# Squares of query and key in the gated-delta stage: summed per token by ScalarE on the turned tiles

## The chip, the cores and the metric

One core of one Trainium2 chip runs the whole kernel in one launch. The metric is the device time of a launch in microseconds (us). The engines are named as in the profile: PE (matmuls), PEld (its weight loads), DVE (VectorE), ACT (ScalarE), POOL (GpSimd) and SP (which issues the weight transfers).

## What is computed

The reference is two networks of two layers each, for 512 tokens of width 1024. Each layer of the first network has a gated-delta branch, a differential-attention branch and a merge; each layer of the second has three kinds of attention and a feed-forward part. The change touches only the gated-delta branch, eight heads of width 128 in each of two layers. There the query and key of a token are divided by their length before a chunked recurrence runs over the tokens, forward and backward:

```python
def l2norm(x):
    return x * lax.rsqrt(jnp.sum(x * x, axis=-1, keepdims=True) + EPS)
...
    qkv = jax.nn.silu(short_conv(jnp.concatenate([q, k, v], axis=-1), conv_w))
    q, k, v = jnp.split(qkv, (GDN_QK, 2 * GDN_QK), axis=-1)
    ...
    q = l2norm(heads(q, GDN_DK))
    k = l2norm(heads(k, GDN_DK))
    v = heads(v, GDN_DV)
```

The sum of squares of every token's query and key is what the change computes in another way.

## The kernel before

The stage is `delta_phase`. The order of the work is written out by hand: each engine has its own list, and semaphores tie the lists together. A head's query and key lie with the 128 channels on the partitions and the 512 tokens along the row (`q`, `kk`), four chunks of 128 tokens. The loop over heads is `core(i, p, first, ahead)`, one version for each engine; `cores` (L880) calls it for heads 0 to 7. In each layer there are eight heads, and while head i runs, the engines prepare head i+1 and the weights of head i+2 (`ahead` is 2 for heads 0 to 5, 1 for head 6 and 0 for head 7).

The end of a head is the part the change touches. It is the last round (s = 3) of the recurrence over the four chunks:

- ACT scales two small products (L1261). Then it squares the next head's query and key into the tiles that held the convolution (`square`, L1178 to L1180, two instructions of 128x512), copies the turned key from a PSUM bank to `tmk` (`copy_k`, L1194 to L1198), copies the first projection tile of head i+2 into `pad` (`pad_copy`, L1166) and makes the high part of the weights (`st.high(act, i + 2, 1)`, L235).
- PE turns the next head's key into bank XB after round s = 2 (`turn_k`, L987). After round 3 it runs `sums` (L1001 to L1008): eight matmuls with a chunk of the squares as weights and a column of ones as the moving side, which leave the sums of each token on the partitions. Bank XB is shared by many users in a fixed order, the tuples X_HEAD0, X_CORE0, X_CORE and X_LAST (L777 to L780); `scratch` makes PE wait until the user before has read it (`x_taken`).
- DVE runs `norms` (L1330 to L1340): it takes the sums out of the bank (L1334, L1335), forms reciprocals and beta factors, copies a table (`table`, L1312) and makes the low part of the weights (`st.low(dve, i + 2, 1)`, L241). That needs the high part from ACT.

The next head begins with two sets of matmuls on PE (key by key, query by key, L1057), a piece of the projection `gemm` (L254, L257, L258: nine matmuls, `some(fill, 3)`) that needs the low part just made, and on DVE with the matrix `Nn` (L1377), which stands behind `st.low` in DVE's list. PE turns `Nn` (L1062), runs another nine projection matmuls and then the first of five steps that double the size of the inverted triangular blocks (`level`, L1037). Ahead of head 0 the same parts run once in an order of their own (L1145 to L1155, L1280 to L1299, L1447 to L1461).

For the end of a head before, out of `out_squares` (L1206 to L1209), ACT already uses the form of squaring that the change brings in: four instructions of 128x128 with an accumulated sum. Each is two records in the trace, an ACTIVATE and an ACTIVATION_READ_ACCUMULATOR.

Of the kernel before, what the change touches and what calls it, by code (L numbers as in the profile page):

```python
# [7 lines left out]
F32 = mybir.dt.float32  # L8
F32R = mybir.dt.float32r
I32 = mybir.dt.int32  # L10
ALU = mybir.AluOpType
ACT = mybir.ActivationFunctionType
AX_X = mybir.AxisListType.X

P = 128
# [5 lines left out]
EPS = 1e-6  # L21
# [91 lines left out]
def nth(i, per, j):  # L113

    return i * per + (j + 1)
# [658 lines left out]
INNER = LEVELS - 2  # L774


X_HEAD0 = ("arg", "k", "ss")  # L777
X_CORE0 = ("gf", "gb", "arg", "v", "k", "ss")
X_CORE = ("gf", "gb", "o", "arg", "v", "k", "ss")
X_LAST = ("gf", "gb", "o", "v", "out")  # L780


def scratch_use(name, core):

    if core < 0:
        return X_HEAD0.index(name)
    if core == 0:
        return len(X_HEAD0) + X_CORE0.index(name)
    base = len(X_HEAD0) + len(X_CORE0) + (core - 1) * len(X_CORE)
    return base + (X_CORE if core < HEADS - 1 else X_LAST).index(name)  # L790


def delta_phase(k, st, following, pA, cg, tab, yS):
# [16 lines left out]
    B = k.bank  # L810
    NS = NTOK
    XB, OB, AB, YB = 2, 3, 4, 6
    QUAD = NS * HALF
    H = (slice(0, HALF), slice(HALF, P))
    with ExitStack() as ctx:
        pad = k.sb(ctx, "pad", [P, 3, SEQ + CONV_W - 1], F32)
        cw = k.sb(ctx, "cw", [P, 3, CONV_W], F32)
        hc = k.sb(ctx, "hc", [P, 2, 5, 2 * NS], F32)
        sm = k.sb(ctx, "sm", [P, 2, 32], F32)
        cv = k.sb(ctx, "conv", [P, 3, SEQ], F32)  # L820
        q = k.sb(ctx, "q", [P, SEQ], F32)
        kk = k.sb(ctx, "k", [P, 2, SEQ], F32)
# [19 lines left out]
        yt = tmv.rearrange("p c n -> p (c n)")  # L842
        bt = O
        st4 = k.sb(ctx, "st4", [P, 3, NS], F32)


        SS, CQ, RHO2, BP, LOG, RINV = 0, 4, 8, 12, 20, 24

        def small(p, at, n=NS):
            return sm[:, p, at:at + n]  # L850
# [4 lines left out]
        def b4(bank):  # L855
            return bank[:, :].rearrange("p (c n) -> p c n", n=P)
# [28 lines left out]
        with nc.Block() as block:  # L885
# [63 lines left out]
            def _(pe):  # L949
# [20 lines left out]
                def scratch(name, core):  # L970
                    use = scratch_use(name, core)
                    if use > 0:
                        pe.wait_ge(x_taken, use)
# [24 lines left out]
                        last = pe.transpose(B[XB][:, c * P:(c + 1) * P], cv[:, 2, c * P:(c + 1) * P], k.ident)  # L998
                    last.then_inc(x_ready, 1)

                def sums(h, core):  # L1001
                    pe.wait_ge(sq_ready, nth(h, 2, 1))
                    scratch("ss", core)
                    for j in range(2):
                        for c in range(NS):
                            last = pe.matmul(B[XB][:, j * NS + c:j * NS + c + 1], cv[:, j, c * P:(c + 1) * P], k.ones[:, 0:1],
                                             start=True, stop=True)
                    last.then_inc(x_ready, 1)  # L1008

                def turn_out(h, core, use="o"):  # L1010
# [40 lines left out]
                def core(i, p, first=False, ahead=2):  # L1051
                    fill = stream(i, ahead)
                    pe.wait_ge(silu_ready, i * 3 + 2)
                    for x, bank in ((kk[:, p], YB + 1), (q[:, :], YB)):
                        for c in range(NS):
                            sl = slice(c * P, (c + 1) * P)
                            last = pe.matmul(B[bank][:, sl], kk[:, p, sl], x[:, sl], start=True, stop=True)  # L1057
# [3 lines left out]
                    for c in range(NS):  # L1061
                        last = pe.transpose(B[AB][:, c * P:(c + 1) * P], Nn[:, c], k.ident)  # L1062
# [22 lines left out]
                    for c in range(NS):  # L1085
                        for d in range(2):
                            last = pe.matmul(blocks(AB + 1, H[d])[:, c], L[H[1 - d], d, c, H[d]], Xf[H[1 - d], d, c, H[1 - d]],
                                             start=True, stop=True)
# [14 lines left out]
                    for s in range(NS):  # L1103
# [4 lines left out]
                        else:  # L1108
                            for d in range(2):
                                c = chunk(d, s)  # L1110
# [3 lines left out]
                        for d in range(2):  # L1114
                            c = chunk(d, s)
# [23 lines left out]
                            turn_k(i + 1, 1 - p, i)  # L1139
                        some(fill, 1)  # L1140
                    if ahead:
                        sums(i + 1, i)
                    drain(fill)

                fill = gemm(0, (0, 1, 2, 3))  # L1145
# [4 lines left out]
                some(fill, 8)  # L1150
                turn_k(0, 0, -1)
                some(fill, 4)
                sums(0, -1)
                drain(fill)
                cores(core)  # L1155
                turn_out(HEADS - 1, HEADS - 1, "out")
# [2 lines left out]
            def _(act):  # L1159
# [15 lines left out]
                    act.wait_ge(tile, h * 4 + 4)  # L1175
                    act.activation(zs[:, p], B[1][:, :], ACT.Silu).then_inc(taken, 1)

                def square(h, p, j):  # L1178
                    act.wait_ge(silu_ready, nth(h, 3, j))
                    act.activation(cv[:, j], (q[:, :], kk[:, p])[j], ACT.Square).then_inc(sq_ready, 1)  # L1180

                def decay_exp(h, core):
                    act.wait_ge(x_ready, scratch_use("arg", core) + 1)
# [7 lines left out]
                        act.wait_ge(o_done, h)  # L1191
                    act.activation(qte[:, d], B[XB][:, :], ACT.Exp).then_inc(x_taken, 1)

                def copy_k(h, core):  # L1194
                    act.wait_ge(x_ready, scratch_use("k", core) + 1)
                    if h > 0:
                        act.wait_ge(kd_ready, h * 2)
                    act.activation(tmk[:, :, :], b4(B[XB]), ACT.Copy).then_inc(x_taken, 1)  # L1198

                def roots(h, p):  # L1200
# [23 lines left out]
                def core(i, p, first=False, ahead=2):  # L1224
                    if ahead:
                        pad_copy(i + 1, 1)
                    if not first:
                        out_squares(i - 1)
                    roots(i, p)
                    if ahead > 1:  # L1230
                        st.high(act, i + 2, 0)
                    copy_xt(i, 0)
                    if not first:
                        out_rms(i - 1)
                    for a in range(INNER):
                        if a > 0:
                            copy_xt(i, a)
                        if a == 4 and not first:
                            high_part(i - 1)
                        act.wait_ge(w_ready, nth(i, INNER + 1, a))  # L1240
                        if a < INNER - 1:
                            act.activation(X[:, :, :, :], quads(YB), ACT.Copy).then_inc(inv_ready, 1)
                        else:
                            act.activation(Xf[H[0], :, :, H[0]], quads(YB)[H[0]], ACT.Copy).then_inc(full_act, 1)
                        if a < 2:
                            row_exp(i, a, i, first)
                        if a == 1 and ahead:
                            pad_copy(i + 1, 2)
                        if a == 3 and ahead:
                            decay_exp(i + 1, i)  # L1250
                    act.wait_ge(p_ready, nth(i, INNER + 1, INNER))
                    act.activation(Q[:, 0], blocks(AB + 1, slice(0, P)), ACT.Copy, scale=-1.0).then_inc(qlast_ready, 1)
                    act.wait_ge(t_ready, nth(i, INNER + 1, INNER))
                    act.activation(XT[:, 0], blocks(YB, slice(0, P), QUAD), ACT.Copy).then_inc(xt_ready, 1)
                    act.wait_ge(w_ready, nth(i, INNER + 1, INNER))
                    act.activation(Xf[H[0], 0, :, H[1]], blocks(YB, H[0]), ACT.Copy).then_inc(full_act, 1)
                    for s in range(NS):
                        for d in range(2):
                            c = d * NS + chunk(d, s)
                            act.wait_ge(y_ready, nth(i, 2 * NS, 2 * s + d))  # L1260
                            act.activation(vn[:, d], B[YB + d][:, 0:P], ACT.Copy, scale=small(p, BP + c, 1)).then_inc(vn_ready, 1)  # L1261
                        if not ahead:
                            continue
                        if s == 0:
                            silu_z(i + 1, 1 - p)
                            silu(i + 1, 1 - p, 0)
                        elif s == 1:
                            silu(i + 1, 1 - p, 1)
                        elif s == 2:
                            silu(i + 1, 1 - p, 2)  # L1270
                            act.preload_act_table_set(LN_EXP)
                        else:
                            square(i + 1, 1 - p, 0)
                            square(i + 1, 1 - p, 1)
                            copy_k(i + 1, i)
                            if ahead > 1:
                                pad_copy(i + 2, 0)
                                st.high(act, i + 2, 1)
# [10 lines left out]
                silu(0, 0, 0)  # L1289
                silu(0, 0, 1)  # L1290
                silu_z(0, 0)
                square(0, 0, 0)
                square(0, 0, 1)
                copy_k(0, -1)
                silu(0, 0, 2)
                act.preload_act_table_set(LN_EXP)
                pad_copy(1, 0)
# [7 lines left out]
            def _(dve):  # L1305
                chain = Chain(dve, step)
                CONV = 1 + 3 * (CONV_W - 1)
                BEFORE = 1 + CONV + 2
                CORE = NS + CONV + 2

                def table(h, p):
                    dve.tensor_copy(hc[:, p, :, :], tab[:, h:h + 1, :, :].rearrange("p o q n -> p (o q) n")).then_inc(hc_ready, 1)  # L1312
# [16 lines left out]

                def norms(h, p, core):  # L1330

                    dve.wait_ge(x_ready, scratch_use("ss", core) + 1)
                    dve.wait_ge(hc_ready, h + 1)
                    chain(dve.tensor_scalar(small(p, CQ), B[XB][:, 0:NS], EPS, P * EPS, ALU.add, ALU.mult))  # L1334
                    dve.tensor_scalar(small(p, SS), B[XB][:, NS:2 * NS], EPS, None, ALU.add).then_inc(x_taken, 1)  # L1335
                    dve.wait_ge(x_taken, scratch_use("ss", core) + 1)
                    chain(dve.reciprocal(small(p, RHO2), small(p, SS)))
                    dve.tensor_tensor(small(p, BP, 2 * NS).rearrange("p (d c) -> p d c", d=2), hc[:, p, QB].rearrange("p (d c) -> p d c", d=2),
                                      small(p, RHO2).unsqueeze(1).broadcast_to([P, 2, NS]), ALU.mult).then_inc(rho_ready, 1)
                    dve.wait_ge(rho_ready, h + 1)  # L1340
# [1228 lines left out]
```

## Time and profile before

| | |
|---|---|
| Time, median of 3 runs | 4000.46 us (3999.05 to 4002.78) |
| Profiled execution | 4005.42 us, span of the core 4003.6 us |
| Granted PE clock, mean over the span | 0.918 |
| PE busy | 3357.7 us (84%) |
| DVE busy | 1803.4 us (45%) |
| ACT busy | 1517.2 us (38%) |
| POOL busy | 254.0 us (6%) |

The profile shows one execution. Starts are microseconds from the start of the span; a timeline row is the start, the length, the engine, the line, the operation and its tiles, with the idle time of the engine before it in brackets and what ended it. A row of several instructions (x4) gives the length from the first start to the last end. PE ends are modelled and overlap the next start. The two layers of the stage lie at about 72 to 592 us and 1262 to 1785 us of the span.

### The profile page before, as it was taken

How to read it: one execution, taken by the hardware profiler on the slowest of the kernel's cores; microseconds unless marked ns; L12 is line 12 of the kernel's file. 1: busy time of each engine (PE TensorE's matmuls, PEld its weight loads, DVE VectorE, ACT ScalarE, POOL GpSimd, SP SyncE). 2: the span in 40 equal slices, each digit the busy share in tenths (PEclk: the TensorE clock that was granted, in tenths of full speed). 3: DMA queues.
4: the chain of work that ended last, by engine and by line, in shares of the span. 5: the costliest groups of instructions: out<-in, count | busy, mean ns of one | idle time of the engine just before them, and what ended most of it. 6: DMA issues, size and time to landing. Idle time of an engine off the chain costs nothing. (4 is left out here: it accounts for less than half of the span.)

```text
span 4003.6 us, 57657 instructions
## 1 busy us (share of the span) xinstructions
PE 3357.7 (84%) x22812; PEld 2557.3 (64%) x22812; DVE 1803.4 (45%) x2802; ACT 1517.2 (38%) x2627; POOL 254.0 (6%) x196
## 2 busy tenths in 40 slices
PE   4889879989796888979999795886899968868999
PEld 2667757666574666757666573554688845546887
DVE  4556542455333556542455332555333335553333
ACT  3334332455423343332455423443333234423332
POOL 0123120000000222110000000000000000000000
PEclk8999989999797999989999797997999979979999
DMA  2111103212122101103122122110233221102332
GB/s 79 43 33 44 33 5 88 57 45 60 33 73 57 43 23 44 33 22 84 43 52 53 43 63 65 39 53 22 74 94 94 73 54 43 43 21 85 95 101 76
DMA packets 381111, 218.62 MB, mean 55 GB/s; under 512 B 31728, under 2 KB 363760, under 8 KB 380528
## 3 DMA queue, kind: packets, MB, share of 16 engines
q1 hardware_dynamic: 380912, 215.82, 20.0%
q8 instruction: 142, 2.33, 0.2%
q14 instruction: 57, 0.47, 0.0%
HBM read 213.70 MB, written 2.10 MB: 54 GB/s over the span
## 5 line engine op out<-in xcount | busy, mean ns | idle before, releaser
L254 PE MATMUL bank<-hT,ws 128*128 128x512 f32 x2144 | 939.4, 438 | 201.3 <-DVE ws L241 140.6
L257 PE MATMUL bank<-hT,ws 128*128 128x512 f32 x2144 | 865.6, 404 | 0.0
L258 PE MATMUL bank<-hT,ws 128*128 128x512 f32 x2144 | 864.4, 403 | 0.0
L254 PEld LDWEIGHTS bank<-hT,ws 128*128 128x128 f32 x2144 | 419.9, 196 | 361.2 <-issue 247.1
L241 DVE TENSOR_TENSOR ws<-raw,ws 128x2048 fp32r<-128x2048 f32 x200 | 461.8, 2309 | 375.4 <-ACT ws L235 375.4
L235 ACT ACTIVATE ws<-raw 128x2048 fp32r<-128x2048 f32 x200 | 382.0, 1910 | 483.9 <-PE bank L254 349.6
L258 PEld LDWEIGHTS bank<-hT,ws 128*128 128x128 f32 x2144 | 419.7, 196 | 95.5
L257 PEld LDWEIGHTS bank<-hT,ws 128*128 128x128 f32 x2144 | 421.4, 197 | 87.2 <-issue 16.1
L638 PE MATMUL bank<-uS,ws 128*128 128x512 f32 x512 | 203.0, 397 | 0.0
L637 PE MATMUL bank<-uS,ws 128*128 128x512 f32 x512 | 203.0, 396 | 0.0
L634 PE MATMUL bank<-uS,ws 128*128 128x512 f32 x512 | 202.8, 396 | 0.0
L1323 DVE SCALAR_TENSOR_TENSOR conv<-pad,cw,conv 128x512 f32<-128x512 f32 x192 | 190.0, 990 | 7.1
L1734 DVE TENSOR_REDUCE sc<-bank 128x1 f32<-128x512 f32 x128 | 83.0, 685 | 242.8 <-PE bank L1599 242.6
L254 PE MATMUL bank<-yS,ws 128*128 128x512 f32 x384 | 154.2, 402 | 19.2 <-DVE ws L241 19.2
L257 PE MATMUL bank<-yS,ws 128*128 128x512 f32 x384 | 153.8, 400 | 0.0
L258 PE MATMUL bank<-yS,ws 128*128 128x512 f32 x384 | 153.4, 399 | 0.0
L675 DVE TENSOR_TENSOR xT<-xT,bank 128x512 f32<-128x512 f32 x128 | 87.9, 688 | 130.5 <-PE bank L638 128.9
L671 DVE TENSOR_TENSOR uS<-us,uS 128x512 fp32r<-128x512 f32 x64 | 44.3, 692 | 220.4 <-ACT uS L659 220.4
L2238 ACT ACTIVATE AT<-bank 128x256 f32<-128x256 f32 (+2 forms) x64 | 39.9, 624 | 240.3 <-PE bank L2112 240.3
L1599 PE MATMUL bank<-qk 64*128 64x512 f32 x256 | 91.3, 698 | 38.1 <-ACT pr L1673 33.5
L411 PE MATMUL bank<-sq,cc 128*128 128x512 f32 x112 | 59.4, 691 | 69.0 <-ACT sq L394 69.0
L655 ACT ACTIVATE ur<-bank 128x512 f32<-128x512 f32 x64 | 38.3, 598 | 195.1 <-PE bank L258 195.1
(333 smaller groups left out, 4989.9 us busy)
## 6 DMA issues: line engine op xcount, KB each, us to landing
raw<-in_w_in SPq DMA_DIRECT2D x196, 512.0 KB, 4.5
raw<-in_w_ff SPq DMA_DIRECT2D x128, 512.0 KB, 4.5
raw<-in_w_out SPq DMA_DIRECT2D x32, 512.0 KB, 4.5
raw<-in_w_pa SPq DMA_DIRECT2D x16, 512.0 KB, 5.4
raw<-in_w_pb SPq DMA_DIRECT2D x16, 512.0 KB, 5.4
raw<-in_w_in SPq DMA_DIRECT2D x16, 256.0 KB, 4.5
xT<-in_xT SPq DMA_DIRECT2D x1, 2048.0 KB, 9.9
out_xT<-xT SPq DMA_DIRECT2D x1, 2048.0 KB, 6.3
```

The source lines that it names most:

```text
L235: act.activation(self.k.ws[:, c % 2, 0], self.k.raw[:, c % 2], ACT.Copy).then_inc(self.high_done, 1)
L241: dve.tensor_tensor(self.k.ws[:, c % 2, 1], self.k.raw[:, c % 2], self.k.ws[:, c % 2, 0].bitcast(F32), ALU.subtract).then_inc(self.low_don ...
L254: first = pe.matmul(out, hi, x[:, 0, k], start=(k == 0), stop=False)
L257: pe.matmul(out, hi, x[:, 1, k], start=False, stop=False)
L258: last = pe.matmul(out, lo, x[:, 0, k], start=False, stop=(k == KT - 1))
L634: first = pe.matmul(o, hi, uS[:, 0, kk], start=(kk == 0), stop=False)
L637: pe.matmul(o, hi, uS[:, 1, kk], start=False, stop=False)
L638: last = pe.matmul(o, lo, uS[:, 0, kk], start=False, stop=(kk == 3))
L675: dve.tensor_tensor(k.xT[:, n], k.xT[:, n], k.bank[4 + n % 4][:, :], ALU.add).then_inc(added, 1)
L1323: ins = dve.scalar_tensor_tensor(cv[:, j], pad[:, j, w:w + SEQ], cw[:, j, w:w + 1], cv[:, j], ALU.mult, ALU.add)
L1599: pe.matmul(B[4 + m][:, :], qk[pr_, 0, n * P:(n + 1) * P], qk[pr_, 1], start=True, stop=True).then_inc(s_ready, 1)
L1734: dve.tensor_reduce(sc[:, n, m:m + 1], B[4 + m][:, :], AX_X, ALU.max, negate=True).then_inc(max_ready, 1)
```

## The change

Before, ACT squares query and key as tiles of 128x512, and PE sums the squares over the partitions with eight matmuls of one column. After, the key's turned tile, which PE makes anyway, is squared by ACT straight from the bank, in four instructions of 128x128 that each leave the sum of a row in a column of `sm`; after each of the four ACT waits until it has completed. The copy of the turned key follows these squares. PE then turns the query as well (`turn_q`, four transposes in the same bank, in the place of `sums`), and ACT squares and sums that in the same way (`norm_q`). DVE takes the sums from `sm`.

```diff
-X_CORE = ("gf", "gb", "o", "arg", "v", "k", "ss")
+X_CORE = ("gf", "gb", "o", "arg", "v", "k", "q")
...
-                def sums(h, core):
-                    pe.wait_ge(sq_ready, nth(h, 2, 1))
-                    scratch("ss", core)
-                    for j in range(2):
-                        for c in range(NS):
-                            last = pe.matmul(B[XB][:, j * NS + c:j * NS + c + 1], cv[:, j, c * P:(c + 1) * P], k.ones[:, 0:1],
-                                             start=True, stop=True)
+                def turn_q(h, core):
+                    pe.wait_ge(silu_ready, h * 3 + 1)
+                    scratch("q", core)
+                    for c in range(NS):
+                        last = pe.transpose(B[XB][:, c * P:(c + 1) * P], q[:, c * P:(c + 1) * P], k.ident)
                     last.then_inc(x_ready, 1)
...
-                def square(h, p, j):
-                    act.wait_ge(silu_ready, nth(h, 3, j))
-                    act.activation(cv[:, j], (q[:, :], kk[:, p])[j], ACT.Square).then_inc(sq_ready, 1)
+                def squares(h, p, at):
+                    for c in range(NS):
+                        act.activation(junk[:, :], B[XB][:, c * P:(c + 1) * P], ACT.Square,
+                                       accum_out=sm[:, p, at + c:at + c + 1]).then_inc(sq_ready, 1)
+                        act.wait_ge(sq_ready, h * 2 * NS + (0 if at == SK else NS) + c + 1)
+
+                def norm_q(h, p, core):
+                    act.wait_ge(x_ready, scratch_use("q", core) + 1)
+                    squares(h, p, SQ)
+                    act.sem_inc(x_taken, 1)
...
-                def copy_k(h, core):
+                def copy_k(h, p, core):
                     act.wait_ge(x_ready, scratch_use("k", core) + 1)
                     if h > 0:
                         act.wait_ge(kd_ready, h * 2)
+                    squares(h, p, SK)
                     act.activation(tmk[:, :, :], b4(B[XB]), ACT.Copy).then_inc(x_taken, 1)
...
-                            square(i + 1, 1 - p, 0)
-                            square(i + 1, 1 - p, 1)
-                            copy_k(i + 1, i)
+                            copy_k(i + 1, 1 - p, i)
+                            norm_q(i + 1, 1 - p, i)
...
-                    dve.wait_ge(x_ready, scratch_use("ss", core) + 1)
+                    dve.wait_ge(sq_ready, (h + 1) * 2 * NS)
                     dve.wait_ge(hc_ready, h + 1)
-                    chain(dve.tensor_scalar(small(p, CQ), B[XB][:, 0:NS], EPS, P * EPS, ALU.add, ALU.mult))
-                    dve.tensor_scalar(small(p, SS), B[XB][:, NS:2 * NS], EPS, None, ALU.add).then_inc(x_taken, 1)
-                    dve.wait_ge(x_taken, scratch_use("ss", core) + 1)
+                    chain(dve.tensor_scalar(small(p, CQ), small(p, SQ), EPS, P * EPS, ALU.add, ALU.mult))
+                    chain(dve.tensor_scalar(small(p, SS), small(p, SK), EPS, None, ALU.add))
```

The same exchange is made ahead of head 0, where `copy_k` and `norm_q` stand in the place of the two squares and the copy.

## Rows read from the trace of the kernel before

**Rows 1.** Instructions of DVE's line L1334 and what ended the idle time before them.

```profile
L1334 DVE TENSOR_SCALAR sm<-bank x16: 160/161/163, 114.0 to 1737.0; 128x4 f32<-128x4 f32 x16
  issue: 35.3, 12
```

**Rows 2.** Timeline, DVE at the end of head 0 of the first layer.

```profile
184.43 0.16 DVE L1334 TENSOR_SCALAR sm<-bank 128x4 f32<-128x4 f32 x1 [2.94 <-issue]
...
185.34 2.29 DVE L241 TENSOR_TENSOR ws<-raw,ws 128x2048 fp32r<-128x2048 f32 x1
187.55 1.12 DVE L1377 SCALAR_TENSOR_TENSOR Nn<-bank,sm,EB 128x128 f32<-128x128 f32 x4
```

**Rows 3.** Timeline, PE in the same stretch.

```profile
182.50 1.84 PE L1006 MATMUL bank<-cc,conv 128*128 128x1 f32 x16
184.20 1.14 PE L1057 MATMUL bank<-k 128*128 128x128 f32 x8
...
187.74 0.47 PE L254 MATMUL bank<-hT,ws 128*128 128x512 f32 x1 [1.51 <-issue]
...
192.46 0.69 PE L1037 MATMUL bank<-X,L 64*64 64x64 f32 x32
```

**Rows 4.** Timeline, ACT in the same stretch.

```profile
180.22 0.62 ACT L1180 ACTIVATE conv<-q 128x512 f32<-128x512 f32 x1
...
181.26 0.59 ACT L1198 ACTIVATE tmk<-bank 128x512 f32<-128x512 f32 x1
181.74 0.60 ACT L1166 ACTIVATE pad<-bank 128x512 f32<-128x512 f32 x1
182.21 1.92 ACT L235 ACTIVATE ws<-raw 128x2048 fp32r<-128x2048 f32 x1
```

**Rows 5.** Timeline, ACT: a square with accumulated sum, and two chained instructions.

```profile
587.25 0.28 ACT L1209 ACTIVATE tmv<-bank 128x128 f32<-128x128 f32 x1
587.40 0.22 ACT L1209 ACTIVATION_READ_ACCUMULATOR tmv<-bank 128x1 f32 x1
...
123.21 0.20 ACT L1203 ACTIVATE sm<-sm 128x4 f32<-128x4 f32 x1
123.45 0.20 ACT L1204 ACTIVATE sm<-sm 128x4 f32<-128x4 f32 x1
```

**Rows 6.** Timeline, the end of head 6 of the first layer.

```profile
542.61 0.59 ACT L1198 ACTIVATE tmk<-bank 128x512 f32<-128x512 f32 x1
543.35 1.92 PE L1006 MATMUL bank<-cc,conv 128*128 128x1 f32 x16 [0.23 <-ACT tmk L1198]
546.59 1.13 DVE L1377 SCALAR_TENSOR_TENSOR Nn<-bank,sm,EB 128x128 f32<-128x128 f32 x4 [0.46 <-PE bank L1057]
```

**Rows 7.** Timeline ahead of head 0 of the first layer.

```profile
108.96 0.60 PE L991 MATMUL bank<-cc,k 128*128 128x128 f32 x4
109.59 0.60 ACT L1198 ACTIVATE tmk<-bank 128x512 f32<-128x512 f32 x1 [4.24 <-PE bank L991]
112.15 1.84 PE L1006 MATMUL bank<-cc,conv 128*128 128x1 f32 x16
114.03 0.16 DVE L1334 TENSOR_SCALAR sm<-bank 128x4 f32<-128x4 f32 x1 [14.73 <-PE bank L1006]
```

**Rows 8.** Timeline, PE after longer idle times, first layer.

```profile
125.36 0.77 PE L254 MATMUL bank<-hT,ws 128*128 128x512 f32 x1 [6.71 <-DVE ws L241]
...
132.06 0.69 PE L1037 MATMUL bank<-X,L 64*64 64x64 f32 x32
...
347.84 0.65 PE L254 MATMUL bank<-hT,ws 128*128 128x512 f32 x1 [2.40 <-ACT zs L1176]
```

**Rows 9.** Windows: stretch, length, busy of PE, PEld, DVE, ACT, POOL; granted clock; DMA.

```profile
125.30:129.40 4.10, 4.04 (x10) 3.13 (x11) 3.06 (x7) 1.91 (x1) 0.00 (x0) 0.50 0.65 177
...
187.70:192.50 4.80, 4.76 (x26) 3.73 (x26) 4.67 (x10) 1.92 (x1) 0.00 (x0) 1.00 0.75 200
...
519.90:523.50 3.60, 0.00 (x0) 0.00 (x0) 3.50 (x4) 0.57 (x1) 2.15 (x2) 0.81 0.00 0
523.50:527.00 3.50, 2.73 (x48) 2.42 (x48) 1.42 (x3) 0.87 (x3) 0.00 (x0) 0.50 0.02 5
```

More of the change, by code:

```diff
@@ L774 @@
 INNER = LEVELS - 2
-X_HEAD0 = ("arg", "k", "ss")
-X_CORE0 = ("gf", "gb", "arg", "v", "k", "ss")
-X_CORE = ("gf", "gb", "o", "arg", "v", "k", "ss")
+X_HEAD0 = ("arg", "k", "q")
+X_CORE0 = ("gf", "gb", "arg", "v", "k", "q")
+X_CORE = ("gf", "gb", "o", "arg", "v", "k", "q")
 X_LAST = ("gf", "gb", "o", "v", "out")
@@ L818, in delta_phase @@
         hc = k.sb(ctx, "hc", [P, 2, 5, 2 * NS], F32)
-        sm = k.sb(ctx, "sm", [P, 2, 32], F32)
+        sm = k.sb(ctx, "sm", [P, 2, 36], F32)
         cv = k.sb(ctx, "conv", [P, 3, SEQ], F32)
@@ L844, in delta_phase @@
         st4 = k.sb(ctx, "st4", [P, 3, NS], F32)
-        SS, CQ, RHO2, BP, LOG, RINV = 0, 4, 8, 12, 20, 24
+        junk = k.sb(ctx, "junk", [P, P], F32)
+        SS, CQ, RHO2, BP, LOG, RINV, SK, SQ = 0, 4, 8, 12, 20, 24, 28, 32
         def small(p, at, n=NS):
@@ L1141, in core @@
                     if ahead:
-                        sums(i + 1, i)
+                        turn_q(i + 1, i)
                     drain(fill)
@@ L1152, in _ @@
                 some(fill, 4)
-                sums(0, -1)
+                turn_q(0, -1)
                 drain(fill)
@@ L1291, in _ @@
                 silu_z(0, 0)
-                square(0, 0, 0)
-                square(0, 0, 1)
-                copy_k(0, -1)
+                copy_k(0, 0, -1)
+                norm_q(0, 0, -1)
                 silu(0, 0, 2)
@@ L1307, in _ @@
                 CONV = 1 + 3 * (CONV_W - 1)
-                BEFORE = 1 + CONV + 2
-                CORE = NS + CONV + 2
+                BEFORE = 1 + CONV + 3
+                CORE = NS + CONV + 3
                 def table(h, p):
```

## Prediction

> **What bounds the kernel now.** PE is the busiest engine, but that is an average over stages with different limits, so I went to the stage that the diff touches. I asked first for the edited lines one by one, then for the timeline at the end of a head, engine by engine, then for the granted clock around PE's longer idle times. The edited line on DVE runs 16 times: once ahead of each head, eight heads, two layers. In 12 of them the idle time before it has one pattern [rows 1]. These are the 12 ends of heads 0 to 5, where two heads lie ahead; the others are two ends of head 6 and two starts ahead of head 0. One of the 12 stands for all.
>
> There the reader is to see one chain. DVE waits 2.94 us, takes the sums at 184.43, makes the low part of the weights from 185.34, and only then begins Nn at 187.55 [rows 2]. PE has finished its matmuls for the next head and sits idle 1.51 us until that low part is there, at 187.74 [rows 3]. So the low part is late for both engines at once, and everything behind it in the head hangs on it. ACT's high part, from which DVE makes the low part, ended at 182.21 + 1.92 = 184.13 [rows 4], 1.21 us ahead of the low part's start. That is all the room ACT has. The sums on PE run from 182.50, and the next matmuls start at 184.20: 1.70 us of PE's queue [rows 3].
>
> **The new ACT work.** Removed are two squares, 180.22 to 181.26, 1.04 us [rows 4]. Added are eight squares of 128x128 with an accumulated sum, each followed by a wait for itself. The same instruction stands in the trace, without that wait: from the start of the ACTIVATE to the end of its accumulator read 587.40 + 0.22 - 587.25 = 0.37 us [rows 5]. A wait of ACT for its own last instruction adds 0.04: the second of two chained ones starts at 123.45, the first ended at 123.21 + 0.20 [rows 5]. So 0.41 us a piece and 1.64 for four. No row shows this form with the wait. The lower bound is the 0.28 of the ACTIVATE alone [rows 5]; the upper is 0.37 plus 0.15, what passes between ACT's copy ending at 543.20 and PE starting on it at 543.35 [rows 6]: 0.52. I take 0.41, because it is the same instruction on the same engine.
>
> The Trainium skill, "ScalarE: Activation LUTs", section "What ACT_TABLE_LOAD costs", prices an ACTIVATE with immediate operands at 186 ns + 0.833 ns an element and gives no price for reading the accumulator. An estimate from that page is 0.29 us a square, where the row shows 0.37; the sum below would be some 11 us lower by it.
>
> **The path at the 12 ends.** The turned key is in the bank long before, so the four key squares start at 180.22, and the copy of the key moves from 181.26 to 180.22 + 1.64 = 181.86. It takes 0.59 [rows 4] and PE sees it 0.15 later [rows 6], at 182.60. PE is free at 182.50 [rows 3], so the copy's delay costs PE only 0.10. Four transposes take 0.60, and ACT starts 0.03 after they end [rows 7]: 183.23. Four query squares: 184.87. DVE's norms get their input at about 185.0, 0.6 later than now. This would already be a loss; but it isn't what is late last.
>
> Behind the query squares in ACT's list stand the copy into `pad` and the high part. They had started at 181.74 and 182.21 [rows 4], before PE had even begun the sums. Now they wait for PE's transposes and four more squares: the copy starts at 184.87, 3.13 us later. The high part ends at 182.21 + 3.13 + 1.92 = 187.26, DVE can start the low part 0.15 later, at 187.41 against 185.34 [rows 2]: 2.07 us. The norms and the table are done by then and cost nothing. Nn and PE's projection both shift by 2.07, for 12 ends 24.8 us. With 0.28 a piece the same walk gives 1.45 (17.4 us), with 0.52 it gives 2.95 (35.4 us).
>
> The sums that leave PE give nothing back here: PE's slot goes from 1.70 to at most 0.60, but PE then waits for the low part. The copies and roots that follow on ACT in the next head come 3.1 us later, but before ACT's next high part, which waits for PE's first projection matmul, so they stay covered. POOL's work on the key starts 0.75 later and is wanted only in the next head's recurrence; if that cover were gone it would cost those 0.75. The table and the register of `sm` cost nothing of note. No DMA is moved; SP's loads follow the later high and low parts, and are wanted a head later.
>
> **The clock.** PE's idle time grows. Its matmuls for the next head end 1.51 before 187.74, at 186.23, 2.03 us after 184.20 [rows 3]. They now start by 182.60 + 0.60 = 183.20 and end by 185.23; the projection starts at 187.74 + 2.07 = 189.81: 4.6 us idle. After 1.51 us the clock stayed at 1.00, that is 2.4 GHz, over the whole stretch [rows 9]. After an idle stretch of 3.6 us it stood at 0.50, 1.2 GHz [rows 9]; after 6.71 us too [rows 8, 9]; even after 2.40 us the first matmul took 0.65 [rows 8] where it takes 0.47 at full clock [rows 3]. A fall is thus likely at each of the 12 ends. Its price: from the first projection matmul to the first doubling step PE has 192.46 - 187.74 = 4.72 us of its own work at full clock [rows 3], and the same took 132.06 - 125.36 = 6.70 after the 6.71 us [rows 8]. Up to 1.98, nothing if no fall. I take 1.5, nearer to the upper row, since 4.6 lies between idle times that both brought a fall, less some of the slow time that passes in the idle itself. 12 x 1.5 = 18.0 us.
>
> The Trainium skill speaks against the change here: "TensorE: Matmul & The Clock Gate", section "HAM oscillation — how this bites in real kernels", says that a burst of matmuls after a wait starts cold each time. By that the 1.5 is paid at every end, and by the row with 1.51 us idle it would be nothing.
>
> **The other four.** At the end of head 6 no high or low part follows. The copy is 0.60 later, and after it 0.60 + 0.03 + 1.64 = 2.27 stand in the place of the sums' 1.92 [rows 6]: the norms come 0.95 later. Nn already waits 0.46 for PE [rows 6], so 0.5; twice, 1.0 (bounds 0 and 3). Ahead of head 0 the key squares start at 109.59, the copy is seen by PE at 109.59 + 1.64 + 0.59 + 0.15 = 111.97, before PE gets there at 112.15. Then 112.15 + 0.60 + 0.03 + 1.64 + 0.15 = 114.57 against 114.03 [rows 7]: 0.54, twice, 1.1.
>
> **Sum.** 24.8 + 18.0 + 1.0 + 1.1 = 44.9 us. The profiled execution took 4005.42 us with a span of 4003.6, 5 us above the median of 4000.46. The sum on the profiled one gives 4050; on the median, which I forecast, 4045.
>
> **The rivals.**
> - The high part is late, but the clock stays up or falls where it costs nothing. For it: the 1.51 us without a fall. Against it: every idle time of 2.40 and more in the rows. 26.9 us, 4027 (4019 to 4040 by the bounds of a square).
> - The slow clock lasts beyond the first doubling step, as after the 3.6 us idle, where it was still 0.50 over the next 3.5 us in which PE worked only 2.73 [rows 9]. The further steps have little dense PE work. If another 4 us of path ran at half rate, 2 us more at each end: 4069.
> - Faster. PE's own queue is the bound at the ends of the heads, and not DVE's low part. Then each of 16 places gains 1.70 - 0.60 = 1.10 us, 17.6 in all: 3983. It decides once the low part is done before PE has finished its matmuls for the next head. Against it: PE's idle 1.51 there, and that ACT's room is 1.21 while its list grows by 3.13.
> - The delay is taken back later in the head, because a transfer or a list that doesn't hang on Nn sets its end. Then about 4000. Against it: the recurrence at the head's end hangs on the inverse, and that on Nn.
>
> **How the numbers follow.** Forecast 0.58, no clock loss 0.24, longer slow clock 0.09, PE bound 0.05, taken back 0.04. The forecast's own bounds are 17.4 + 12 + 1 = 30 to 35.4 + 24 + 4 = 63 us. The range of 8 in 10 reaches down into the second case and up to the forecast's upper end: 4022 to 4064. About 0.2% (8 us) is what a measurement of this kernel can tell from no change. Faster 0.05, same 0.04, slower 0.91.
>
> **What would show it.** Right: squares at a pitch near 0.41; DVE's low part started by ACT's high part, not by DVE's own list, about 2.1 later; PE idle some 4.6 us ahead of the projection, and 0.50 in the clock behind it. Wrong: a pitch near 0.28 (smaller loss), PE's idle still near 1.5, a clock of 1.00 there, or a head no longer than before.

## The result and the profile after

The changed kernel takes 4045.4 us (median of 4 runs, 4044.61 to 4047.01) against 4000.91 for the kernel before beside it: 1.0112 times, interval 1.0094 to 1.0129. It is slower, and the forecast of 4045 holds. The profiled execution shows where the instructions went. The first row is the span, the second the busy time of the engines, their share of the span and their instructions:

```profile
span 4042.8 us, 57513 instructions
...
PE 3346.7 (83%) x22620; PEld 2541.2 (63%) x22620; DVE 1809.3 (45%) x2802; ACT 1549.0 (38%) x2851; POOL 255.3 (6%) x196
```

PE has 11 us less to do than before, ACT 32 us more, and neither number is the 44 us that the kernel lost. That loss is read at the end of a head. The timeline of ACT at the end of head 0 of the first layer, which answers to [rows 4]:

```profile
178.99 0.27 ACT L1179 ACTIVATE junk<-bank 128x128 f32<-128x128 f32 x1
179.14 0.20 ACT L1179 ACTIVATION_READ_ACCUMULATOR junk<-bank 128x1 f32 x1
179.38 0.28 ACT L1179 ACTIVATE junk<-bank 128x128 f32<-128x128 f32 x1
...
180.58 0.60 ACT L1205 ACTIVATE tmk<-bank 128x512 f32<-128x512 f32 x1
181.98 0.28 ACT L1179 ACTIVATE junk<-bank 128x128 f32<-128x128 f32 x1 [0.81 <-PE bank L1006]
...
183.72 0.60 ACT L1165 ACTIVATE pad<-bank 128x512 f32<-128x512 f32 x1 [0.17 <-ACT junk L1179]
184.22 1.90 ACT L235 ACTIVATE ws<-raw 128x2048 fp32r<-128x2048 f32 x1
```

The squares come every 0.40 us. ACT waits 0.81 for PE's transposes, squares again, and begins the high part 5.23 us after its first square; before it was 1.99. DVE in the same stretch, which answers to [rows 2]:

```profile
183.64 0.17 DVE L1339 TENSOR_SCALAR sm<-sm 128x4 f32<-128x4 f32 x1 [3.40 <-issue]
...
186.25 2.29 DVE L241 TENSOR_TENSOR ws<-raw,ws 128x2048 fp32r<-128x2048 f32 x1 [1.60 <-ACT ws L235]
188.46 1.12 DVE L1381 SCALAR_TENSOR_TENSOR Nn<-bank,sm,EB 128x128 f32<-128x128 f32 x4
```

The bracket behind the low part is the result in one line: DVE had done the norms, and then sat idle 1.60 us until ACT's high part was there. Before, the low part waited for nothing but DVE's own list. PE, which answers to [rows 3]:

```profile
181.32 0.63 PE L1006 MATMUL bank<-cc,q 128*128 128x128 f32 x4
181.78 1.06 PE L1056 MATMUL bank<-k 128*128 128x128 f32 x8
182.68 1.06 PE L1056 MATMUL bank<-q,k 128*128 128x128 f32 x8
188.64 0.77 PE L254 MATMUL bank<-hT,ws 128*128 128x512 f32 x1 [4.91 <-DVE ws L241]
...
195.23 0.69 PE L1036 MATMUL bank<-X,L 64*64 64x64 f32 x32
```

PE is idle for 4.91 us where it was 1.51. Its first projection matmul then takes 0.77 where it took 0.47, and it needs 6.59 us to the first doubling step where it needed 4.72. The windows say why (length, busy time of PE, PEld, DVE, ACT and POOL, granted clock, DMA):

```profile
183.80:188.60 4.80, 0.00 (x0) 0.00 (x0) 3.06 (x7) 4.13 (x13) 0.00 (x0) 0.71 0.00 2
188.60:192.60 4.00, 3.96 (x9) 3.03 (x10) 3.04 (x7) 1.91 (x1) 0.00 (x0) 0.50 0.68 189
192.60:195.20 2.60, 2.60 (x14) 1.94 (x12) 1.94 (x4) 0.00 (x0) 0.00 (x0) 1.00 0.49 120
```

The clock fell while PE was idle, stayed at 1.2 GHz over the nine projection matmuls, and came back with the transposes of Nn.

For all kernels below, this table gives the means over the 12 ends that have two heads ahead (both layers), counted from ACT's first square at that end (in the changed kernel, e1, e2, e4 and e6 to e10 the first with an accumulated sum, in the others the first of the two of 128x512). "Doubling" is the first doubling step. "Projection" is PE's first projection matmul behind the key and query matmuls. "Stage" runs from DVE's first instruction of the stage to the start of the gating of head 7 (`gate_out`; in the kernel before 72.11 to 589.85 and 1263.32 to 1783.09), both layers added, in one profiled execution.

| kernel | low part | Nn | projection | doubling | stage, us | time, us |
|---|---|---|---|---|---|---|
| before | 5.12 | 7.33 | 7.52 | 12.25 | 1037.5 | 4000.9 |
| after | 7.26 | 9.47 | 9.65 | 16.59 | 1082.3 | 4045.4 |
| e1 after, no self waits | 6.74 | 8.95 | 9.13 | 16.07 | 1076.7 | 4046.7 |
| e4 after, PE kept busy | 7.27 | 9.48 | 9.66 | 14.41 | 1062.6 | 4032.2 |
| e8 after, high part between | 6.47 | 8.68 | 8.86 | 15.60 | 1071.2 | 4034.8 |
| e2 after, high part between, low part first | 4.12 | 7.36 | 6.62 | 12.67 | 1038.7 | 3998.3 |
| e3 before, low part first | 4.05 | 7.16 | 6.44 | 11.92 | 1035.3 | 3992.6 |
| e5 before, weights early | 1.30 | 5.65 | 5.76 | 10.52 | 1013.8 | 3972.7 |
| e6 after, weights early | 1.29 | 6.27 | 5.48 | 11.02 | 1022.2 | 3982.4 |
| e7 the same, no self waits | 1.29 | 6.06 | 4.96 | 10.82 | 1019.2 | 3978.1 |
| e10 the same, POOL held back | 1.29 | 5.01 | 4.96 | 9.77 | 1009.3 | 3969.4 |
| e9 the same, copy into pad early | 1.29 | 5.01 | 4.41 | 9.77 | 1007.8 | 3965.4 |
| e11 before, weights early, POOL held back | 1.30 | 5.20 | 5.76 | 10.52 | 1019.6 | 3974.5 |

What lies outside the stage (span less stage) differed between the 13 profiled executions from 2956 to 2970 us, although no edit touches it. So a difference of a few microseconds is read from the ends first, then from the stage, and not from the time. The kernel before was timed again beside each group: 4000.9 beside the changed kernel, 4003.7 beside e1 to e4, 4004.6 beside e5 to e8, 4004.7 beside e9 to e11. The ratios below are to the kernel before beside that run.

### The profile page after: what moved, and what is told of

The parts are those of the page before. It is cut to its first block and busy times, and to the rows that moved or that the text cites. A ratio compares the mean times of both kernels' runs of the same rounds, so it can differ in the third digit from the quotient of the medians.

```text
span 4042.8 us, 57513 instructions
## 1 busy us (share of the span) xinstructions
PE 3346.7 (83%) x22620; PEld 2541.2 (63%) x22620; DVE 1809.3 (45%) x2802; ACT 1549.0 (38%) x2851; POOL 255.3 (6%) x196
```

## Experiments on the cause

**e1.** Does ACT's list carry the loss? The squares are written to the tiles of the finished convolution, so none waits for the one before it; the shared tile `junk` goes.

```diff
-                        act.activation(junk[:, :], B[XB][:, c * P:(c + 1) * P], ACT.Square,
+                        act.activation(cv[:, 1 if at == SK else 0, c * P:(c + 1) * P], B[XB][:, c * P:(c + 1) * P], ACT.Square,
                                        accum_out=sm[:, p, at + c:at + c + 1]).then_inc(sq_ready, 1)
-                        act.wait_ge(sq_ready, h * 2 * NS + (0 if at == SK else NS) + c + 1)
...
                     squares(h, p, SQ)
+                    act.wait_ge(sq_ready, (h + 1) * 2 * NS)
                     act.sem_inc(x_taken, 1)
```

> The changed kernel with the squares written to columns of their own, so that none waits for the one before it. Theory (the loss runs through ACT's list: squares, copy into pad, high part, then DVE's low part): pitch 0.25 instead of 0.40, the copy into pad 0.6 us earlier after the first square (4.1 instead of 4.73), Nn earlier by the same, PE still idle over 4 us and the clock still at 0.50 behind it: 7 us less, 4038. Rival (the squares' cost is hidden and only the clock costs): Nn may move, but the time stays at 4045 within 3.

ACT and DVE at the end of head 0:

```profile
179.53 0.28 ACT L1178 ACTIVATE conv<-bank 128x128 f32<-128x128 f32 x1
...
179.78 0.28 ACT L1178 ACTIVATE conv<-bank 128x128 f32<-128x128 f32 x1
...
186.02 2.29 DVE L241 TENSOR_TENSOR ws<-raw,ws 128x2048 fp32r<-128x2048 f32 x1 [1.60 <-ACT ws L235]
```

The pitch falls to 0.25, and the low part, Nn and the doubling step all come 0.52 us earlier (0.6 was expected). The stage is 5.6 us shorter. The time doesn't show it: 4046.7 (1.0104, interval 1.0088 to 1.0121), runs from 4041.7 to 4048.9, which is what the rival said, and the rest of the profiled execution happened to take 10 us more than in the changed kernel. By the rows the theory holds; by the time alone the run decides nothing.

**e4.** What does the clock cost? PE gets 16 matmuls that nobody reads, into a bank that is free there, so that it is idle for a shorter time.

```diff
                         last.then_inc(kk_ready, 1)
+                    if not first and ahead:
+                        pe.wait_ge(s_ready, i * 2 * NS)
+                        for n in range(16):
+                            pe.matmul(B[AB][:, 0:P], kk[:, p, 0:P], kk[:, p, 0:P], start=True, stop=True)
                     some(fill, 3)
```

> The changed kernel with 16 more matmuls of 128x128, whose results nobody reads, on PE behind the key and query matmuls of heads 1 to 6, some 3.9 us in the idle time of 4.9. Theory of the clock: it stays at 1.00, the first doubling step comes 4.7 us after the first projection matmul instead of 6.6 to 7.3, and the slow spell in the recurrence of each head, which the changed kernel has lost in most heads, comes back: 1.6 us an end, 4025. Rival (the 2 us come from something else than the clock): 4045 or more.

PE's timeline (each of the 16 matmuls leaves two records), and behind it the window of the projection with its clock:

```profile
185.40 3.74 PE L1061 MATMUL bank<-k 128*128 128x128 f32 x32
190.47 0.47 PE L254 MATMUL bank<-hT,ws 128*128 128x512 f32 x1 [1.34 <-issue]
...
195.22 0.69 PE L1036 MATMUL bank<-X,L 64*64 64x64 f32 x32
```

```profile
190.40:195.30 4.90, 4.83 (x26) 3.78 (x30) 4.77 (x10) 1.92 (x1) 0.00 (x0) 1.00 0.77 202
```

Low part, Nn and projection stay where the change put them. With 1.34 us of idle time instead of 4.91 the clock is 1.00 and the doubling step comes 4.75 after the first projection matmul, as in the kernel before. The stage is 19.7 us shorter, the time 13 us (4032.2; 1.0065, interval 1.0048 to 1.0082). More work on PE made the kernel faster. The 25.1 us of stage that are still lost against before are, within a microsecond, the 12 shifts of 2.14.

**e8 and e2.** Is the late high part the whole cause? In e8 it moves into ACT's wait for the transposes. In e2, besides that, DVE makes the low part ahead of the norms. All squares stay in both.

```diff
                             copy_k(i + 1, 1 - p, i)
+                            if ahead > 1:
+                                st.high(act, i + 2, 1)
                             norm_q(i + 1, 1 - p, i)
                             if ahead > 1:
                                 pad_copy(i + 2, 0)
-                                st.high(act, i + 2, 1)
...
+                    if ahead > 1:
+                        st.low(dve, i + 2, 1)
                     if ahead:
                         norms(i + 1, 1 - p, i)
                     if ahead > 1:
                         table(i + 2, p)
-                        st.low(dve, i + 2, 1)
```

The part above the dots is e8; e2 has both.

> The changed kernel with the high part between the copy of the key and the query squares alone; DVE keeps the norms ahead of the low part. Theory: the query squares then end 0.9 us later, at about 5.5 after the first, the norms follow, and the low part behind them starts at 6.6 instead of 7.3: F and Nn only 0.6 earlier, PE still idle over 4 us and at 0.50 after it: 4038. Rival (ACT's late high part is the whole cause): 4000, as with both moves.

> The changed kernel with ACT's high part between the copy of the key and the query squares, where ACT waits for PE, and with DVE's low part ahead of the norms. All squares stay. Theory: the low part starts about 4.1 us after the first square instead of 7.3, Nn at 7.2 instead of 9.47, PE's idle falls to about 1.7 us, the clock stays at 1.00: 3992 to 4001, the whole loss is gone. Rival (the added ACT work of 2.2 us at each end is paid wherever it stands): 4015 or more.

First two rows DVE and PE of e8, then the same of e2, then two windows of e2 (the ends of heads 0 and 1):

```profile
185.46 2.29 DVE L241 TENSOR_TENSOR ws<-raw,ws 128x2048 fp32r<-128x2048 f32 x1
...
187.86 0.77 PE L254 MATMUL bank<-hT,ws 128*128 128x512 f32 x1 [4.11 <-DVE ws L241]
```

```profile
185.43 2.40 DVE L241 TENSOR_TENSOR ws<-raw,ws 128x2048 fp32r<-128x2048 f32 x1 [2.86 <-ACT ws L235]
...
187.92 0.47 PE L254 MATMUL bank<-hT,ws 128*128 128x512 f32 x1 [1.87 <-DVE ws L241]
```

```profile
187.90:193.40 5.50, 5.03 (x22) 3.61 (x23) 5.23 (x15) 3.25 (x12) 0.00 (x0) 1.00 0.73 190
248.80:255.20 6.40, 6.33 (x25) 4.78 (x25) 5.82 (x16) 3.29 (x12) 0.00 (x0) 0.73 0.63 164
```

With the high part alone moved (e8) the query squares end later, the norms with them, and the low part stands behind the norms: it starts at 6.47 after the first square instead of 7.26, PE is still idle 4.11 and slow behind it. The time is 4034.8 (1.0078, interval 1.0063 to 1.0092). With both moves (e2) the low part no longer stands behind the new squares at all; it starts at 4.12, and against the kernel before the loss is gone: stage 1038.7, time 3998.3 (0.9981, interval 0.9971 to 0.9990), with every square of the change in place. So the squares cost by what stood behind them, and there were two things, one behind the other. The clock I had wrong: PE's idle of 1.87 brought a fall at eight of the 12 ends (0.73 in the second window, where the doubling step comes 6.3 after the projection), and none at the other four (1.00, 5.5).

**e3.** Is the low part the bound in the kernel before too? Only DVE's order is changed, as in the lower part of the diff above.

> The kernel before with one edit: DVE makes the low part ahead of the norms. Theory (PE and DVE both wait for the low part at the 12 ends): the low part starts 4.0 us after the first square instead of 5.1, PE's projection 1.1 earlier, the first doubling step 0.8 earlier: 3991. Rival (the norms set Nn and Nn sets the head): no change, 4000.

PE's timeline in e3:

```profile
186.89 0.47 PE L254 MATMUL bank<-hT,ws 128*128 128x512 f32 x1 [0.43 <-issue]
189.52 0.66 PE L1062 MATMUL bank<-cc,Nn 128*128 128x128 f32 x4 [0.34 <-DVE Nn L1383]
...
192.37 0.69 PE L1037 MATMUL bank<-X,L 64*64 64x64 f32 x32
```

The projection starts 1.08 earlier, but then PE waits 0.34 for Nn: the doubling step comes at 11.92 instead of 12.25, a third of a microsecond where I had expected 0.8. 2.2 us of stage; the time is 3992.6 (0.9971, interval 0.9961 to 0.9982), of which the stage explains a part only.

e3 is also the fair partner of e2: DVE's order is the same, and only the change and the moved high part differ. Against it e2's doubling step comes 0.75 later and its stage is 3.4 us longer. At the four ends of e2 without a fall the doubling step comes at 12.12, 0.2 behind e3, as Nn does; the rest is the fall at the other eight. So in e2 the squares still cost a little, and part of what hides it is the gain of DVE's order.

## Experiments towards a better version

**e5 and e6.** ACT sits idle after round 2 of the recurrence. There the high part fits, in the kernel before (e5) and in the changed one (e6); the low part goes ahead of the norms as in e2.

```diff
                             silu(i + 1, 1 - p, 2)
                             act.preload_act_table_set(LN_EXP)
+                            if ahead > 1:
+                                st.high(act, i + 2, 1)
...
                                 pad_copy(i + 2, 0)
-                                st.high(act, i + 2, 1)
```

> The kernel before, with ACT's high part moved from the end of the head into ACT's idle time after round 2 of the recurrence, and DVE's low part ahead of the norms. Theory (with the low part out of the way the end is set by PE's own list): PE goes without a pause from its key and query matmuls, which end 6.0 us after the first square, into the projection; first doubling step at 10.8 instead of 12.25: 18 us less, 3983. Rival (a high part in round 2 delays the scaled products on ACT, or the low part delays the state on DVE): what is gained at the end is lost in the rounds, 3990 to 4000.

> The changed kernel with the same two moves. Theory (the change itself is no loss once the weights don't stand behind it: PE's place falls from 1.70 to about 0.46, and the norms come 0.45 later): key and query matmuls end at 4.75 instead of 6.0, norms at 4.65, Nn at 5.5, first doubling step at 10.2: 24 us less than before, 3977, and 6 less than the kernel before with the same moves. Rival (the squares on ACT are a loss of themselves): slower than the kernel before with the same moves.

DVE, PE and POOL of e5 at the end of head 0:

```profile
184.85 0.18 DVE L1338 RECIPROCAL sm<-sm 128x4 f32<-128x4 f32 x1
185.07 0.76 DVE L1339 TENSOR_TENSOR sm<-hc,sm 128x8 f32<-128x8 f32 x1
...
186.07 0.48 PE L254 MATMUL bank<-hT,ws 128*128 128x512 f32 x1
...
190.82 0.69 PE L1037 MATMUL bank<-X,L 64*64 64x64 f32 x32
...
182.13 3.67 POOL L910 TENSOR_TENSOR kd<-tmk,hc 128x512 f32<-128x512 f32 x2 [25.14 <-PE bank L1135]
```

In e5 PE goes into the projection with no idle time, and the doubling step comes 1.73 earlier than in the kernel before. The stage is 23.7 us shorter, the time 3972.7 us, 0.9922 (0.9908 to 0.9935): more than the 18 us expected. e6 gives 3982.4, 0.9941 (0.9929 to 0.9953): better than both kernels at hand, but by its ends (0.50 later) and its stage (8.4 us longer) slower than e5; the intervals of the two times overlap at their edges. I had expected the contrary. Rows of e6 at the end of head 4, POOL, DVE and PE:

```profile
418.41 3.14 POOL L911 TENSOR_TENSOR kd<-tmk,hc 128x512 f32<-128x512 f32 x2 [25.64 <-ACT tmk L1205]
...
420.68 0.90 DVE L1340 TENSOR_SCALAR sm<-sm 128x4 f32<-128x4 f32 x1 [1.02 <-ACT junk L1179]
...
421.56 0.47 PE L254 MATMUL bank<-hT,ws 128*128 128x512 f32 x1 [0.73 <-ACT pad L1165]
```

Two new things are late. DVE's first small norm lasts 0.90 instead of 0.17, until 421.58, just when POOL's work on the key ends (421.55). And PE waits 0.73 for the copy into `pad`, which stands behind the squares on ACT.

**e7, e10 and e9.** e7 is e6 with e1's edit. e10 is e7 with POOL's work on the key held back; e9 is e10 with the copy into `pad` moved to ACT's idle time after round 1. e11 holds POOL back in e5.

```diff
                 def core(i, p, first=False, ahead=2):
                     if not first:
                         pool.wait_ge(o_done, i)
+                    pool.wait_ge(x_taken, scratch_use("gf", i) + 1)
                     k_decay(i, p, i - 1)
...
                             silu(i + 1, 1 - p, 1)
+                            if ahead > 1:
+                                pad_copy(i + 2, 0)
```

The part above the dots is e10 and e11; e9 has both, and no `pad_copy` behind the squares.

> The one before it in this list, with the squares in columns of their own and without their waits for themselves. Theory: norms at 4.1, Nn at 4.9, but PE's list sets the end now (4.65 + 4.75 = 9.4): first doubling step at 9.4 to 9.6, 8 us less than with the waits, 3968. Rival (the wait costs nothing where the weights are out of the way): 3977 again.

> As the run with the weights early and no self waits, with one more move: POOL's work on the key held back. Theory (DVE's small operations on SBUF tiles last as long as POOL's): the norms take 0.17 to 0.2 us each again, Nn at 4.9 instead of 6.06, first doubling step at 9.7 to 9.8 since the projection still waits for the copy into pad: 3965. Rival (the 0.9 us of the norm have another cause, such as ACT's write of the sums): Nn stays at 6.06, 3978.

> The changed kernel with the high part early, the low part ahead of the norms, no self waits, and two more moves: the copy into pad after ACT's second silu, and POOL's work on the key held back until the next head's first decay row has been read. Theory (what was left behind in the two runs with the weights early was DVE's small norms waiting for POOL, 0.8 us longer each, and PE's projection waiting for the copy into pad): Nn at 4.9 instead of 6.06, the projection at 4.7, first doubling step at 9.5: 9 to 12 us less than the kernel before with the weights early, 3960. Rival (the squares on ACT stay a loss against the matmuls): 3973 or more.

> The kernel before with the weights early, and with POOL's work on the key held back. Theory (PE's own list sets the end there, so the norm that POOL holds up is hidden): Nn at 5.1 instead of 5.65, but the first doubling step stays at 10.5: 3973 within 4. Rival (Nn sets the end): 0.5 us an end, 6 less, 3967.

DVE and PE of e10 at the end of head 0, and PE of e9:

```profile
184.93 0.17 DVE L1340 TENSOR_SCALAR sm<-sm 128x4 f32<-128x4 f32 x1 [0.50 <-ACT conv L1179]
...
185.86 1.13 DVE L1382 SCALAR_TENSOR_TENSOR Nn<-bank,sm,EB 128x128 f32<-128x128 f32 x4
...
185.81 0.47 PE L254 MATMUL bank<-hT,ws 128*128 128x512 f32 x1 [0.31 <-ACT pad L1165]
```

```profile
182.75 0.48 PE L254 MATMUL bank<-hT,ws 128*128 128x512 f32 x1
185.26 0.66 PE L1061 MATMUL bank<-cc,Nn 128*128 128x128 f32 x4 [0.20 <-DVE Nn L1388]
```

In e7 most of the 0.6 us that the waits had cost brings nothing: the norms get their input 0.53 earlier, but DVE stands still for POOL all the same, and Nn moves by 0.2. Expected was 3968, 3978.1 came (0.9933, 0.9921 to 0.9945). With POOL held back (e10) the norm is 0.17 again, Nn comes 1.05 earlier and the doubling step too: 3969.4, 0.9915 (0.9901 to 0.9928). With the copy early as well (e9) the projection starts 0.55 earlier, but PE then waits for Nn and the doubling step stays at 9.77 (9.5 was expected): 3965.4, 0.9906 (0.9891 to 0.9921), by the ends the same as e10. In e11 Nn moves from 5.65 to 5.20 and the doubling step stays at 10.52, since PE's own list sets it there: 3974.5.

So with the weights out of the way the doubling step comes at 9.77 with the change and 10.52 without it: the squares on ACT, without their waits for themselves, are 0.75 us an end better, through PE's shorter place (0.46 instead of 1.70 in its queue) and after a wait on POOL was removed. The pair that shows it in time is e10 and e11, timed side by side: they differ in the change (and its missing self waits) alone, and each of e10's five times (3968.2 to 3972.0) lies below each of e11's five (3973.0 to 3979.9), the medians 5.1 us apart. That e9 beats e5, the kernel before with the weights early, isn't shown: their times, 0.9906 and 0.9922, have intervals that overlap and weren't taken side by side, and the 6 us between their stages are hardly more than the 5.8 us between the stages of e5 and e11, whose doubling steps come at the same place.

## Why the prediction was right

- **The bound.** That both engines hang on the low part, and that ACT's high part would become what is late, is what the bracket of 1.60 shows, and what e2 shows by taking it away (with e3 beside it).
- **A square at 0.41.** 0.40 measured. The walk along ACT's list: copy into `pad` expected at 4.65 after the first square, 4.73 came; low part at 7.19, 7.26 came; Nn at 9.40, 9.47 came. 2.07 an end was forecast, 2.14 is the mean, 25.7 us for 12 ends. PE's idle time was forecast at 4.6 and came at 4.91, because the four transposes hold PE's queue for 0.46 and not 0.60. POOL's work on the key was to start 0.75 later after the first square; 0.51 came, and it cost nothing.
- **The Trainium skill's figure.** "ScalarE: Activation LUTs", section "What ACT_TABLE_LOAD costs", leaves an estimate of 0.29 us a square; the ACTIVATE record alone agrees (0.27 to 0.28), the whole with the accumulator read and the wait takes 0.40. The 11 us by which the page would have lowered the sum weren't there.
- **The clock, mis-sized but right in its sign.** 1.5 an end was the term, with 1.98 as its upper bound; its lower bound, 1.0 an end, stands on no row. From the first projection matmul to the doubling step it was 6.94 against 4.74: 2.2, above the upper row that I had taken as the bound, because in the later heads the slow time reached past the transposes (6.6 in head 1, 7.3 in head 6 of the first layer). At 11 of the 12 ends the first projection matmul took 0.76 or 0.77; at one, the end of head 1 in the second layer, it took 0.47 and the clock fell behind it. But the recurrence got shorter, by 0.52 in the mean of heads 0 to 5 of both layers (48.10 from the doubling step to the next first square, 48.62 before; head 0 is no shorter). In the kernel before a slow spell lies behind the 2.40 us of idle time there [rows 8]. In the changed kernel the same idle time is there, but the slow spell is missing in three heads of the first layer (at 362, 424 and 486 us the clock is 1.00); the head before these still has it (0.70 from 293 to 298 us). The same stretch of head 4's recurrence, before and after, each with its window:

```profile
408.89 0.50 PE L254 MATMUL bank<-hT,ws 128*128 128x512 f32 x1 [2.40 <-ACT zs L1176]
...
408.80:413.30 4.50, 4.41 (x18) 3.92 (x18) 2.51 (x5) 0.56 (x2) 0.00 (x0) 0.62 0.01 4
```

```profile
422.88 0.50 PE L254 MATMUL bank<-hT,ws 128*128 128x512 f32 x1 [2.40 <-ACT zs L1175]
...
422.00:426.50 4.50, 2.99 (x18) 2.54 (x18) 2.29 (x5) 1.34 (x3) 0.00 (x0) 1.00 0.00 0
```

  That is net 1.7 an end, 20 us. Forecast 18. e4 gives 23 us for the same stretches, of which it loses some 4 again in head 7, so that its whole stage is 19.7 shorter. Why the second spell goes when the first comes isn't settled.
- **The other four.** Forecast 2.1 us together; ahead of head 0 nothing was lost to the first doubling step (59.81 and 60.12 us after the stage's start, before 59.95 and 59.98). The doubling steps at the ends of head 6 came 0.46 and 0.14 later (forecast 0.5 each). But head 6's recurrences took 1.5 us longer, both together, and head 7's stretch to its gating 3.1 us less: 1.0 us gained where 2.1 were to be lost. In head 7 the clock had stood lower in the kernel before (0.60 from 551.4 to 560 us, 0.69 from 1762 to 1773) than it did after (0.77 and 1.00 at the same places). So this miss looks like the clock's too, though no run tests that, and the prediction had no term for it.
- **The sum.** 25.7 + 26.4 - 6.2 = 45.9 us for the 12 ends and the recurrences of heads 0 to 5, less the 1.0 of the other four; the stage grew by 44.8 and the time by 44.5. Forecast 44.9. The mechanism is shown in parts: e4 takes out the clock, e2 nearly all of it. That it comes out within one microsecond is partly luck: the clock costs more at the ends than forecast, gives back in the recurrences and in head 7 what wasn't forecast, and these errors cancel.
- **The rival on the other side**, PE's queue as the bound, is false here and true in e5, where PE goes into the projection without idle time. That is the point from which it decides, and e9 and e10 are where the change pays.

## What to carry to other kernels

Price a new instruction by what stands behind it in its engine's list, and follow that to the engine that waits for it: 2.2 us of added squares cost 2.1 us because a weight split that DVE and PE wait for stood behind them, and next to nothing when it didn't (e2: 1.2 us of stage against the kernel before, 3.4 against e3). Look at what an added idle time does to the granted clock of the matmuls behind it; here it was nearly half of the loss, and useless matmuls earned it back. Before moving work off an engine, move out of the way what others wait for; then the same change, without its self waits and with POOL held back, became a gain at the place it touched (e10 against e11).

## What the runs showed of the hardware

POOL and DVE hold each other up. In e6 a DVE operation on 128x4, from SBUF to SBUF, took 0.90 us and ended within 0.03 us of POOL's 128x512 multiplication; with POOL elsewhere (e10) it took 0.17. In e5, while POOL was running, the two small operations that read PSUM took 0.16 each and the reciprocal, with one SBUF input, 0.18, as in the kernel before; the one with two SBUF inputs took 0.76 and ended with POOL's. POOL's two multiplications took 3.14 (e6) and 3.67 (e5) beside DVE's low part, and 2.04 in the kernel before, where DVE stood idle beside them:

```profile
182.04 2.04 POOL L910 TENSOR_TENSOR kd<-tmk,hc 128x512 f32<-128x512 f32 x2 [25.39 <-PE bank L1135]
```

The Trainium skill, "SBUF — State Buffer", section "Who interferes with whom", says that DVE and POOL share a pair of ports under an exclusive lock, that a DVE operation with two SBUF inputs contends with a POOL operation that reads SBUF, and that one with a single SBUF input contends only in a mode that uses both ports, which `tensor_scalar` can enter. The 0.76 of e5 and POOL's 3.67 beside the low part, which has two SBUF inputs, agree with it. The operation of e6 is a `tensor_scalar` with one SBUF input; that it ran in that mode is shown by no run.

So the change from PSUM to SBUF as the source of the norms, which I had taken as free, had a price that showed only when POOL ran at that time. PSUM as the source lowers it and doesn't take it away: holding POOL back brought Nn 1.05 us forward with the change (e7 to e10) and 0.45 without it (e5 to e11).

The length of PE's idle time alone doesn't tell whether the clock falls. An idle time of 4.11 to 4.91 us was followed by slow matmuls at all 36 ends of the changed kernel, e1 and e8 (6.0 us or more from the projection to the doubling step; 4.7 in e4 at a clock of 1.00). One of 2.40 brought a fall in the kernel before and none in the changed kernel, at the same place of head 4. One of 1.87 brought a fall at eight ends of 12 (e2), and one of 1.51 at none of 12 in the kernel before (4.7 us at each) [rows 3, 9].
